# A block of attention, short convolution and SwiGLU: the first part rebuilt around a turned x, most weights used as plain f32 on two column halves

## What was changed

The program is written anew, with the same split over the cores.

- x comes in twice in two layouts made on the host: turned (T units, 4 of 1 MiB) and by rows (X units, 4). PE no longer turns x, and the X units are not read a second time. The small inputs come in two packs on ACT's queue.
- **K**: for each of the 16 tiles k of the depth, ACT makes xh and wh, DVE the two remainders and a sum of squares (`stream`), and PE adds 24 matmuls of 128 x 512 in fp32r into all eight banks (`key_tile`). K is done before any other unit.
- **Q, B, O, G, U, D** (`unit`): the raw weight is used as f32. A tile takes one matmul with 64 stationary columns, which writes rows 0 to 63 of the bank for even k and 64 to 127 for odd k. Nothing of them is split.
- **C, H**: the same, and the two rows before the own ones in `edge_unit`: four matmuls with 32 stationary columns on four column quarters.
- **X sums** are split as before, for all 8 heads at once (16 x 12 matmuls of 128 x 512, `x_tile`); **V** (`v_pair`) takes f32 matmuls of 64 x 128 on two column halves.
- 14 ring places and areas that are free for a while hold the units, 31 places in all and at most 23 at one time (PLACES). `place_units` gives each unit its place and the count that SP waits for, from a table of supposed durations (5.4 us for a step of K, 1.9 for a unit, 2.8 for C and H, 3.04 for a transfer).
- POOL's powers for x, K and Q become ACT square roots and DVE reciprocals.

```diff
-def hi_slots(free, until, pairs):
...
+STREAM = "T0 K0 K1 T1 K2 K3 T2 K4 K5 T3 K6 K7"
+BEFORE_X = [f"{b}.{m}" for b in ("Q0", "Q1", "C0", "H0", "C1", "H1", "B0", "B1") for m in range(KT // UK)]
+X_PART = "X0 V0 X1 V1 V2 X2 V3 V4 X3 V5 V6 V7"
+AFTER_X = [f"O{b}.{2 * half + m}" for half in range(2) for b in range(DB) for m in range(2)]
...
+RING = 14
...
+PLACES += [("kt", n, 0, UNIT_OF["C0.0"]) for n in range(2)]
+PLACES += [("qq", n, 0, UNIT_OF["Q1.0"]) for n in range(2)]
...
+PLACES += [("qq", n, AFTER_SCORES, UNIT_OF["G1.0"]) for n in range(2)]
...
+SLOTS = [(f"{b}.{m}", s) for b, m in [("H0", 2), ("H0", 3)] + [(b, m) for b in ("C1", "H1") for m in range(4)] for s in range(3)]
+SCORE_AT = {SLOTS[3 * h]: h for h in range(HEADS)}
+COMBINE_AT = {SLOTS[3 * h + 4]: h for h in range(HEADS)}
...
-                    pe.matmul(bank[:, BANK[name], :], operand[:, k, :], hi, start=k == 0, stop=False)
-                    ins = pe.matmul(bank[:, BANK[name], :], operand[:, k, :], lo, start=False,
-                                    stop=k == UK * NUNITS[name] - 1)
...
+                pe.wait_ge(s_xlo, k + 1)
+                for n in range(2 * ST):
+                    if k > 0:
+                        one(n, 0, False)
+                        one(n, 1, False)
+                    ins = one(n, 2, k == KT - 1)
...
+            def unit(name, operand, tiles):
...
+                for kk in range(UK):
+                    if kk % 2 == 0:
+                        side(name, kk // 2)
+                    k = UK * int(m) + kk
+                    rows = slice(0, OWN) if k % 2 == 0 else slice(OWN, P)
+                    ins = pe.matmul(bank[rows, BANK[b], :], operand[:, k, 0:OWN], w[:, kk * NB:(kk + 1) * NB],
+                                    start=k < 2, stop=k >= tiles - 2)
...
+            def edge_unit(name):
...
+                    ins = pe.matmul(bank[kk * EDGE:(kk + 1) * EDGE, EDGE_BANK[b[0]], :], own[:, k, OWN:OWN + EDGE],
+                                    w[:, kk * NB:(kk + 1) * NB], start=k < UK, stop=k >= KT - UK)
...
+            def v_pair(p):
...
+                for h in range(HEADS):
+                    for kk in range(2):
+                        rows = slice(0, OWN) if kk == 0 else slice(OWN, P)
```

More of the change, by code:

```diff
@@ L56 @@
 CT = WIDTH // P
[L57 to L73, removed]
@@ L168, in hi_slots @@
-def hi_slots(free, until, pairs):
[L171 to L181, removed]
-SLOT, SLOT_FREE, SLOT_TURN = slots([place[2] for place in RAW_PLACES], [place[3] for place in RAW_PLACES])
@@ new lines, in _ @@
+            root(q_ssq[0:OWN, :], q_ssq[0:OWN, :], s_qroot, s_qms, 2)
+            for h in range(4):
+                k_out(h)
+            copy_bottom("C0")
+            edge_out("C0")
+            for h in range(4, 8):
+                k_out(h)
+            act.wait_ge(s_qturn, 1)
+            act.wait_ge(s_zero, 1)
+            src = bank[:, SCORE_BANKS[1], :].rearrange("p (h s) -> p h s", s=OWN)
+            for c in range(2):
+                half = slice(c * DK, (c + 1) * DK)
+                act.activation(q_diag[half, :, c * OWN:(c + 1) * OWN], src[half, :, :], ACT.Copy).then_inc(s_qd, 1)
@@ L1494, in side @@
[L1494 to L1498 removed]
+                for k in range(HALF):
+                    pe.transpose(bank[:, TURN_BANK, k * OWN:(k + 1) * OWN], wide[0][:, k * P:(k + 1) * P],
+                                 ident[0:OWN, 0:OWN])
+                for w in range(2):
+                    for k in range(HALF):
+                        first = HALF * OWN + (w * HALF + k) * HALO
+                        ins = pe.matmul(bank[:, TURN_BANK, first:first + HALO], edge[w][:, k * P:(k + 1) * P], fold[:, :],
+                                        start=True, stop=True)
@@ new lines, in v_pair @@
+            def v_pair(p):
+                w = w_raw[place(f"V{p}")]
+                pe.wait_ge(*landed(f"V{p}"))
+                pe.wait_ge(s_zout, 2 * p + 2)
+                if p == 0:
+                    pe.wait_ge(s_evac, NTH["B1"] + 1)
+                for h in range(HEADS):
+                    for kk in range(2):
+                        rows = slice(0, OWN) if kk == 0 else slice(OWN, P)
+                        c = h % 4 * DV
+                        ins = pe.matmul(bank[rows, V_BANKS[h // 4], c:c + DV], z[(2 * p + kk) % 4][:, h, :],
+                                        w[:, (kk * HEADS + h) * DV:(kk * HEADS + h + 1) * DV],
+                                        start=p == 0 and h % 4 == 0, stop=p == PAIRS - 1 and h % 4 == 3)
+                return ins
```

1871 lines of the change are left out of this document (863 added, 1008 removed).

## The computation

```
xn   = rms_norm(x, attn_norm_w);  proj = xn @ w_in            # 2048 x 6144: Q K V B C H, 1024 columns each
q, k = rope(rms_norm(q)), rope(rms_norm(k))                   # 8 heads, each two halves of 64
p    = softmax(q k^T / 8, masked by chunks of 64)             # one for each half
attn = rms_norm((p0 - lam * p1) @ v, subln_w) * (1 - lam0)
conv = B * conv3(C * H)                                       # causal, depthwise, 3 taps
h    = x + concat(attn, conv) @ w_out                         # 2048 x 2048
out  = h + (silu(fn @ w_gate) * (fn @ w_up)) @ w_down         # fn = rms_norm(h), 2048 x 5632 and back
```

## Baseline

| | |
|---|---|
| three runs | 796.47 us median (796.21 to 796.68) |
| profiled execution, span of the slowest core (its whole time is not listed apart) | 795.6 us; the other cores 782.2 to 793.7 us |
| busy: PE, DVE, ACT, POOL | 627.4 us (79%), 612.1 us (77%), 503.5 us (63%), 70.0 us (9%) |
| moved by DMA | 220.78 MB, mean 277 GB/s |

### One profiled run, no edit

How to read it: one execution, slowest core, us unless ns; L and a number is a source line. 1 busy time by engine, 2 the same in 40 slices (tenths; PEclk the granted TensorE clock), 3 DMA queues, 4 the chain that set the end, 5 groups by cost and what they waited for, 6 DMA issues and landing times.

```text
span 795.6 us, 8608 instructions; the slowest of 8 cores (782.2 to 795.6 us)
## 1 busy us (share of the span) xinstructions
PE 627.4 (79%) x2677; PEld 487.0 (61%) x2677; DVE 612.1 (77%) x561; ACT 503.5 (63%) x500; POOL 70.0 (9%) x44
## 2 busy tenths in 40 slices
PE   3959997999779768958879887688677987876765
PEld 3748665667558658846657665566555765654444
DVE  2656888565886798879988987877887887787786
ACT  4656763535654676657696766766677766666564
POOL 1100052000530144010100000000000000000000
PEclk8969999999989999968776777787777777889999
DMA  7579543454665768999999999999999999999993
GB/s 214 188 228 323 163 156 133 158 184 176 230 237 200 240 201 284 271 302 301 345 342 345 336 331 346 342 342 335 336 343 344 329 345 344 340 342 330 343 341 108
DMA packets 36500, 220.78 MB, mean 277 GB/s; under 512 B 5182, under 2 KB 5223, under 8 KB 11752
## 3 DMA queue, kind: packets, MB, share of 16 engines
q1 hardware_dynamic: 36296, 219.19, 82.4%
q10 hardware_dynamic: 160, 1.05, 0.5%
HBM read 219.70 MB, written 0.52 MB: 277 GB/s over the span
## 4 chain that ended last, share of the span: by engine, by line
DMA 31%; PE 29%; DVE 17%; issue 12%; ACT 6%; SPq 3%; POOL 2%; DVEq 0%; ACTq 0%; POOLq 0%
DMA w_raw<-in_w_gate 16%; DMA w_raw<-in_w_down 12%; PE bank L1376 6%; PE bank L1377 5%; DVE w_lo L902 5%; DVE w_lo L909 4%; ACT w_hi L684 3%; DMA w_raw<-in_w_in 3%; PE bank L1288 3%; PE bank L1289 3%; PE bank L1290 3%; SPq L561 3%; PE bank L1323 2%; PE bank L1324 1%; PE bank L1325 1%
## 5 line engine op out<-in xcount | busy, mean ns | idle before, releaser
L909 DVE TENSOR_TENSOR w_lo<-w_raw,w_hi 128x2048 fp32r<-128x2048 f32 x155 | 352.8, 2287 | 73.3 <-ACT w_hi L684 72.4
L684 ACT ACTIVATE w_hi<-w_raw 128x2048 fp32r<-128x2048 f32 x156 | 296.0, 1910 | 102.6 <-DMA w_raw<-in_w_down 45.6
L1376 PE MATMUL bank<-w_hi,fn_hl 128*128 128x512 f32 x352 | 164.6, 468 | 6.7 <-DVE w_lo L909 5.4
L902 DVE SCALAR_TENSOR_TENSOR w_lo<-w_raw,taps,w_hi 128x512 fp32r<-128x512 f32 x160 | 120.2, 815 | 53.2 <-ACT w_hi L676 53.2
L1377 PE MATMUL bank<-w_lo,fn_hl 128*128 128x512 f32 x352 | 161.0, 458 | 0.0
L676 ACT ACTIVATE w_hi<-w_raw,taps 128x512 fp32r<-128x512 f32 x160 | 101.4, 712 | 32.5 <-DMA w_raw<-in_w_in 31.5
L1376 PE MATMUL bank<-w_hi,hid_hl 128*128 128x512 f32 x176 | 76.1, 432 | 31.5 <-DVE w_lo L909 31.1
L1376 PEld LDWEIGHTS bank<-w_hi,fn_hl 128*128 128x128 f32 x352 | 82.3, 234 | 29.8 <-issue 11.3
L1377 PEld LDWEIGHTS bank<-w_lo,fn_hl 128*128 128x128 f32 x352 | 82.4, 234 | 17.1
L1288 PE MATMUL bank<-w_hi,act_hi 128*128 128x512 f32 (+1 forms) x192 | 79.3, 413 | 12.1 <-DVE w_lo L902 6.1
L1289 PE MATMUL bank<-w_lo,act_hi 128*128 128x512 f32 (+1 forms) x192 | 76.3, 397 | 0.0
(11 more groups left out here) (146 smaller groups left out, 752.8 us busy)
## 6 DMA issues: line engine op xcount, KB each, us to landing
w_raw<-in_w_gate SPq DMA_DIRECT2D x44, 1024.0 KB, 15.6
w_raw<-in_w_up SPq DMA_DIRECT2D x44, 1024.0 KB, 16.5
w_raw<-in_w_down SPq DMA_DIRECT2D x44, 1024.0 KB, 20.6
w_raw<-in_w_in SPq DMA_DIRECT2D x40, 1024.0 KB, 6.9
w_raw<-in_w_out SPq DMA_DIRECT2D x16, 1024.0 KB, 10.2
w_raw<-in_w_in SPq DMA_DIRECT2D x16, 512.0 KB, 5.2
w_raw<-in_x SPq DMA_DIRECT2D x8, 1024.0 KB, 6.4
x_nat<-in_x SPq DMA_DIRECT2D x4, 1024.0 KB, 14.6
```

The lines of the kernel that those rows point to most:

```text
L684: act.activation(dst, src, ACT.Copy).then_inc(s_hi, 1)
L902: ins = dve.scalar_tensor_tensor(out=w_lo[SLOT[u]][:, cols], in0=w_raw[SLOT[u]][:, cols], scalar=norm_col(rows_of(b) * m + kk), in1=w_hi[H ...
L909: dve.tensor_tensor(dst, src, high, ALU.subtract).then_inc(s_lo, 1)
L1376: pe.matmul(bank[:, BANK[name], :], operand[:, k, :], hi, start=k == 0, stop=False)
```

## On the chip

The edit saved 9.1% of the run time.

The changed kernel takes **725.2 us** (median of 4 runs, 724.39 to 751.16) where the kernel before takes 796.58 in the same comparison (796.21 to 801.17): a ratio of **0.9088**, 95% interval 0.9058 to 0.9118. That is faster, by 71.4 us; the forecast was 695 us with a range of 657 to 748. The highest run, 751.16, is one in which the four cores of one die ran at a lower clock (0.84 to 0.86); such runs are left out of the ratios. Two more comparisons of the same kernel gave 719.67 us (ratio 0.9022, 0.9005 to 0.904) and 714.76 (0.899, 0.896 to 0.902).

A forecast was written before the change was run, and what follows sets the result against it. PE bounds the first part, weight transfers at 340 GB/s the second. PE's path to O2.1, 289.7 us, plus 397.8 for 129 units, plus the tail gave a span of 694.0; with 0.9 for the median, 695 us, range 657 to 748.

The forecast's parts named there:

- G0.3: Gate unit where the transfer queue was to stand last, waiting for O2.1; from it on 129 units take 397.8 us.
- K: First stage on PE: 384 matmuls at 0.222 us, full clock, with the splitting hidden beside them; 85.3 us.
- The start: Time before PE's first matmul: first landings, then one ACT copy; 9.5 us taken, between 8 and 12.
- Q, C, H and B with their side work and waits: PE between K and the X sums: Q and B 31.0 us, C and H 53.6, side work 29.2, waits 6.1.
- X and V: PE's X sums, 16 x 12 matmuls of 0.222, 42.6 us; eight V pairs at 2.6, 20.8 us.
- The O units: Six O units, the last term of PE's path in the first part; 11.6 us.
- O2.1: The O unit that PE must use before G0.3 can be transferred; PE through with it at 289.7 us.
- The end: Behind the last landing at 687.5 us: one unit, 1.9 us, then evacuation and output transfer, 4.6 us.
- The widths: Changes of matmul width, about 90 before O2.1, might wait for an empty array: up to 15 us, nothing taken.
- Rival 2: In the f32 units, weight loads of the two halves do not hide: 2.84 us a unit, 745 us; chance 0.15.
- Rival 3: In every unit the column halves do not overlap: 3.88 us a unit, PE bounds throughout, 981 us; chance 0.09.

The follow-up runs named there:

- e9: Changed kernel with all but the last depth tile of each bank on the lower rows, a serial test of the units; 826.63 us (one run).
- e2: Changed kernel with the first pair of matmuls issued twice in every gate, up and down unit; 722.87 us, ratio 0.9078.
- e1: Changed kernel with the third of K's products left out but for one matmul, 127 matmuls fewer; 693.99 us, ratio 0.8697.
- e7: Changed kernel with the first of the 16 X tiles computed five times, 11.2 us more of PE; 728.34 us, ratio 0.9157.
- e8: Changed kernel with the last of the 16 X tiles computed five times, 11.2 us more of PE; 727.52 us, ratio 0.9141.
- e12: Changed kernel with the first pair of matmuls of one gate unit, G1.3, issued 26 times, 21.5 us more of PE; 739.36 us, ratio 0.9274.
- e3: Changed kernel with the first x and K transfers whole instead of in pieces and the large constants pack sent for later; 719.4 us, ratio 0.901.
- e10: The changed kernel once more, unedited, as the measure for two other runs on its chip; 714.76 us, ratio 0.899.
- e11: Changed kernel with the last V pair issued seven times, some 10.5 us more of PE behind the X sums; 750.36 us.
- e6: Changed kernel with the transfers of Q and all later units held until PE has done 15 of 16 K tiles; 735.52 us.
- e5: Changed kernel with each bank's first half of the depth on the lower rows and the second on the upper, so neighbours mostly share a half; 794.1 us.

## Afterwards

### Why the prediction was right, and where it was not

The mechanism holds in its main steps: two column halves carry an f32 matmul each at the same time (1.72 us a unit, 3.43 in e9, which takes the overlap away and with it more than the gain), the second part is bound by transfers (e2), and the first part is worth what it brings forward the transfers (e1, e7, e8). The range held, though the forecast is 30 us off, 42% of the gain. What was off are sizes, and one step: the transfers did not stand at G0.3.

- **K, +15.4 us**, the largest miss and half of it all. 85.3 us were forecast from the pace of one window at full clock; 100.7 were needed, with a matmul every 0.2625 us at a clock of 0.81. The term was sized from one core of one run. On core 4 of e12, at 1.00 throughout, K took 89.0, so 11.7 are the clock's. The other 3.7 lay in the sizing: a matmul starts every 0.227 us at full clock (the 90 of the earlier trace rows count two that only reach into the window; 88 start in it), and the first ones are slower.
- **The start, +5.1**: 14.55 instead of 9.5. I put it at the landing of x; it is the landing of the first K piece, 13.35 (e3 shows 12.51 with whole transfers), and one copy. The earlier trace rows had 12.99 for the first weights, and I chose the nearer row.
- **Q, C, H and B with their side work and waits, -0.1**: 119.8 where 31.0 + 53.6 + 29.2 + 6.1 = 119.9 were summed. That is luck, since large parts cancel. A unit was counted at 1.94 and takes 1.72; the edges were counted at 1.41, by the argument that records start in order and only two overlap, and take 0.99, as all four quarters start within 0.02 us; PE was idle 4.2 us where 6.1 were forecast. Against that stand the changes of width (below) and the clock, 0.95 from 100 to 200 us and 0.81 from 220 to 240. On core 2 of e10, at 0.97 and 1.00, the same stages took 113.8.
- **X and V, -2.1**: a pair of V takes 1.78 from start to start and not 2.6, so the issue does not set it; the X matmuls take 0.227 and not 0.222.
- **The O units, +0.7**, at the clock of 0.81 again; 10.3 for the 11.6 at full clock. Together 19.0.
- **The same sum on a core near full clock.** Core 2 of e10 (0.93 from 20 to 60 us, 1.00 to 100, then 0.97 and 1.00) was through with O2.1 at 290.1, where the forecast says 289.7, and its span was 700.9 against 694.0. But the terms are off by +4.7 (start), +5.6 (K), -6.2 (Q to B), -2.4 (X and V) and -1.3 (O): the sum is right there by cancelling, and the clock alone is not what separates forecast and result.
- **The place of the last stand.** The forecast let the transfers start anew at G0.3, with nothing under way. SP did wait there, but the transfers did not: the DMA share was 0.73 from 262 to 268 us and 1.00 or so ever after, and 1.9 MB were still to be moved (+5.4). e8 and e11 show that the queue runs dry just ahead of that if PE is 11 us later, so PE's path was nearly the right one to sum.
- **The end, +6.9.** From 712 to 716 us the DMA share is 0.06, one of the 16 DMA engines, and the last three units end with its pieces, 2.5 us apart. The kernel before has that too, 74 and 19 GB/s from 782 to 786 us, and I had not looked for it. Its cause stays open. PE's clock of 0.50 in these rows (the level of 1.2 GHz, after stretches in which PE was a third idle or more) does not set the end: the weight loads stood idle for 0.44 before those of the last unit. On core 2 of e10 the last unit was used at 694.66.

```profile
710.00:712.00 2.00, 0.36 (x2) 0.23 (x4) 0.00 (x0) 0.00 (x0) 0.00 (x0) 1.00 0.23 91
712.00:714.00 2.00, 2.00 (x8) 0.35 (x4) 0.00 (x0) 0.00 (x0) 0.00 (x0) 0.66 0.06 25
714.00:716.00 2.00, 2.00 (x8) 0.75 (x8) 0.00 (x0) 0.00 (x0) 0.00 (x0) 0.50 0.06 25
```

- **The widths, put at nothing, with 15 kept in the range: some 13 us.** The rows of C and H show it (the first of these is the quarters):

```profile
160.48 1.07 PE L1187 MATMUL bank<-w_raw,own 128*32 128x512 f32 x8
161.47 0.50 PE L1110 MATMUL bank<-mask_r,ones_r 1*128 1x512 f32 x1
161.90 1.12 PE L1111 MATMUL bank<-k_t,q_diag 128*128 128x512 f32 x2
162.96 1.08 PE L1175 MATMUL bank<-w_raw,own 128*64 128x512 f32 x4
163.96 0.38 PE L1126 MATMUL bank<-ident,spread 128*128 128x2 f32 x2
```

  The quarters take 0.99 to the next start, the score 1.06 and the half unit 1.00, where the same two steps of 0.43 take 0.86 among their like. Each change of width thus costs 0.13 to 0.20; from V to O, both 64 columns wide, nothing is lost (296.30 to 296.40, the distance that V's records have among themselves). At 0.14 for some 90 changes it is 13 us, an estimate. The forecast saw no gap because its 0.97 for a matmul already held 0.11 of one: the units came out too dear, which made up for much of the changes. The Trainium skill (TensorEngine Tiling (Array Packing), Key Properties) has a drain at such changes, and the trace agrees.
- **Rival 2** (loads of the halves do not hide, 2.84 us a unit): not so, 1.72. By the Trainium skill (TensorE: Matmul & The Clock Gate, Part 3, The mechanism) loads overlap only on other row groups; here both halves use all rows, and the measurement decides against it. **Rival 3**, made true for the units, went to 827 us, 4% slower than before; with edges and V serial as well some 880, an estimate, and not 981. I had counted 0.97 for a matmul on one half alone; it is 0.86.

What stays open is why the clock differs. In e12, cores 4 and 7 run the same program on one chip (first window of each, 20 to 100 us):

```profile
20.00:100.00 80.00, 80.00 (x355) 66.24 (x354) 39.32 (x63) 31.84 (x47) 0.00 (x0) 1.00 0.88 298
20.00:100.00 80.00, 80.00 (x309) 66.46 (x308) 36.96 (x60) 30.16 (x44) 0.00 (x0) 0.82 0.90 298
```

PE was 100% busy on both, and neither waited for a transfer. The spans differ by 28.5 us. It is not the transfers (e6); what it is no run here tells.

### What to carry to other kernels

When a stream of transfers with a bounded number of places sets the end, add up the compute engine's path to the release on which the queue last runs dry, and check how near to dry it is by adding a known amount of work on each side of it: a busy share of 1.00 says nothing about the lead. An engine that shows 100% busy need not be what bounds the kernel. And size a dense stretch of matmuls with the clock of several cores, since one window at 1.00 promised 12 us that the slowest core did not have. Take the pace of a matmul from the distance of starts among its like, and count the changes of width apart.

### What the runs showed of the hardware that I had not expected

- f32 matmuls of 64 columns on the two column halves run together at the price of one (a pair every 0.86 us, 1.72 for four), four of 32 columns on the quarters as well (0.99 with a change of width in it); on the same half they follow each other at 0.86 us each (e9).
- A change of the matmul's width in columns cost 0.13 to 0.20 us here; a change of operands and line at the same width nothing.
- TensorE starts matmuls of the other half beside the last of an unfinished row on the first: in e5 eight records at each turn stand in pairs (794 us, where strict order would have come near e9's 827).
- The granted clock in one and the same dense stretch was 1.00 on some cores and 0.81 to 0.82 on others of the same run, alike within pairs of cores (in e12 the spans' clocks are 0.987 and 0.985, 0.907 and 0.909). It came after a stretch at full activity, with the transfers at 0.00 or at 0.9 alike, and lies between the levels of 1.2 and 2.4 GHz: the matmuls of K start evenly, every 0.2625 us in place of 0.227, and not by turns at two paces.
- The last transfers run on one DMA engine: a share of 0.06 and 25 GB/s from 712 to 716 us, and 119 GB/s in the last slice, in the kernel before 108.
